# Prompt attention by query rows with row maxima, its three groups merged from a DRAM scratch, and one work list for TensorE

## The chip, the cores and the metric

The kernel runs on the eight cores of one Trainium2 chip. Every core executes the same program on its own share of the tokens, and no core waits for another inside the program. The metric is device time in microseconds of the slowest core. A core has TensorE (PE, with its weight loads as PEld), VectorE (DVE), ScalarE (ACT), GpSimd (POOL) and SyncE (SP); each executes its own list of instructions in order, and they wait for each other on semaphores. DMA transfers are issued by SP (plain ones) and by POOL (those that cast float32 to bfloat16 on the way) and run on 16 DMA engines.

## What is computed

One layer of a hybrid decoder, for a prompt group (4 sequences of 4096 tokens, half a sequence to a core) and a sample group (128 sequences of 8 new tokens over a past of 2048, 16 sequences to a core). A core holds 2048 prompt rows and 128 sample rows. Cut to what matters:

```python
z  = x @ w_in                        # conv B, C, h | q, k, v of three head groups | branch gates
yc = B * causal_depthwise_conv3(C * h)
for window, dil in ((128, 1), (512, 4), (2048, 16)):
    # rotary q, k; each query sees itself and 128 positions behind it, dil apart; 4 heads of 64
    o, lse = attention(q, k, v)
ya = sum_g exp(lse_g) * o_g / sum_g exp(lse_g)      # head by head
m  = sig(gc) * (yc @ w_conv_out) + sig(ga) * (ya @ w_attn_out)
x1 = LN(alpha * x + m @ w_o)
x2 = LN(alpha * x1 + relu(x1 @ w_up)**2 @ w_down)
```

The outputs are also the new key and value windows. For the sample group these are mostly the old caches moved by 8 rows, which the kernel copies from DRAM to DRAM (`COPIES`, 96 transfers, most of about 1 MB).

## The kernel before

All order is written out by hand: `pe_program`, `act_program`, `dve_program`, `pool_program` and `sp_program` each issue their engine's list, and an object `B` records in the order of PE which PSUM bank a step takes and which semaphore frees it. Tokens come in five blocks (`BLOCKS`: four of 512 prompt rows, one of 128 sample rows). The stages follow one another:

`pe_prev` projects the keys and values of the rows that lie ahead of the core's share, groups 2, 1, 0. Then for each group `pe_qkv` projects q, k and v, and `pe_attn` walks over units of one key block and two heads: `pe_scores` (L517) computes scores with the keys as rows, two banks each, ACT takes the exponential (L777) without a maximum, DVE multiplies by a 0/1 mask (L967), and PE sums the values (L546) and, with a tile of ones, the denominators (L548) into the same bank. All three groups are added, unnormalised, into one tile `UD` (L781, L976). At the end ACT and DVE divide (L740, L742, L939).

`pe_conv` projects the convolution's columns for four channel blocks; between its steps stand the sample group's scores (`pe_sample_scores`, L568), exponentials, transposes and value sums (L598) in batches of four sequences. Its keys and values, `kc` and `vc`, are loaded by POOL (L1185, L1188) into three and five buffers. `pe_gates` is a loop of eight feature blocks by five token blocks with four products each, PSUM in a ring of eight banks. `pe_out` does the output product, first norm, feed-forward and second norm. Rotations (`dve_rope`, `pool_rope`) read q and k from PSUM; DVE makes four products, POOL two sums. SP issues a DRAM copy at chosen steps of PE (`copy_at`, L1246): 3 in the front, 32 in the attention, 20 in the convolution, 16 in the gates, 25 in the output stage. `proj` (L448) is the helper of all projections.

## Time and profile before

| | us |
|---|---|
| median of 3 runs (1629.77 to 1632.71) | 1630.01 |
| profiled execution | 1629.21 |
| its span, slowest core (others from 1619.9) | 1628.2 |
| PE busy | 1229.5 |
| DVE busy | 680.3 |
| ACT busy | 452.1 |
| POOL busy | 220.1 |

The span runs from the first to the last instruction of the slowest core; the profiled execution's own time is 1.0 us more. Busy time is that of one engine and says nothing of when it works, so the stages are read one by one. PE's clock is the mean share of full speed that was granted; 1 is 2.4 GHz and 0.5 is 1.2 GHz. A DMA share near 1 means that all 16 engines are occupied.

### The profile page before, as it was taken

How to read it: one execution, taken by the hardware profiler on the slowest of the kernel's cores; microseconds unless marked ns; L12 is line 12 of the kernel's file. 1: busy time of each engine (PE TensorE's matmuls, PEld its weight loads, DVE VectorE, ACT ScalarE, POOL GpSimd, SP SyncE). 2: the span in 40 equal slices, each digit the busy share in tenths (PEclk: the TensorE clock that was granted, in tenths of full speed). 3: DMA queues.
4: the chain of work that ended last, by engine and by line, in shares of the span. 5: the costliest groups of instructions: out<-in, count | busy, mean ns of one | idle time of the engine just before them, and what ended most of it. 6: DMA issues, size and time to landing. Idle time of an engine off the chain costs nothing.

```text
span 1628.2 us, 22657 instructions; the slowest of 8 cores (1619.9 to 1628.2 us)
## 1 busy us (share of the span) xinstructions
PE 1229.5 (76%) x7248; PEld 615.5 (38%) x7248; DVE 680.3 (42%) x1163; ACT 452.1 (28%) x972; POOL 220.1 (14%) x194
## 2 busy tenths in 40 slices
PE   3639688796844565647466399989899999999994
PEld 1415345353311232323233144434444444444442
DVE  0205253551342122221213044588546535535888
ACT  0103424313352011111112033356431231232442
POOL 3205041050001010101000000044200000000234
PEclk9869577595556777877778699999999999999997
DMA  9991203382328999999939744363564775221012
GB/s 182 159 184 42 58 25 91 103 181 83 103 78 131 159 161 163 175 161 160 153 71 168 154 130 129 122 188 131 104 121 95 146 142 108 62 52 27 39 79 104
DMA packets 60549, 192.27 MB, mean 118 GB/s; under 512 B 5586, under 2 KB 44882, under 8 KB 55444
## 3 DMA queue, kind: packets, MB, share of 16 engines
q0 software_dynamic: 44736, 72.09, 31.9%
q1 hardware_dynamic: 15700, 118.72, 27.2%
q8 instruction: 65, 1.06, 0.3%
q14 instruction: 48, 0.39, 0.1%
HBM read 247.61 MB, written 102.57 MB: 215 GB/s over the span
## 4 chain that ended last, share of the span: by engine, by line
PE 60%; DMA 17%; issue 6%; another core or an unknown queue 6%; DVE 5%; ACT 4%; POOL 1%; DVEq 0%; ACTq 0%; POOLq 0%; SPq 0%
PE ps L716 14%; PE ps L702 14%; PE ps L448 14%; DMA arena<-kc 10%; PE ps L517 4%; PE ps L546 3%; DMA arena<-wqk 3%; DMA arena<-xpt 3%; PE ps L682 3%; PE ps L652 2%; PE ps L490 2%; PE ps L598 2%; DMA v2048p<-arena 1%; DVE arena L967 1%
## 5 line engine op out<-in xcount | busy, mean ns | idle before, releaser
L448 PE MATMUL ps<-arena 128*128 128x512 bf16 (+2 forms) x1760 | 351.6, 359 | 131.8 <-DMA arena<-wcv 61.3
L448 PEld LDWEIGHTS ps<-arena 128*128 128x128 bf16 x1760 | 161.2, 103 | 309.2 <-issue 167.1
L702 PE MATMUL ps<-arena 128*128 128x512 bf16 (+1 forms) x1280 | 242.4, 348 | 1.2 <-ACT arena L896 0.9
L716 PE MATMUL ps<-arena 128*128 128x512 bf16 x1088 | 240.3, 381 | 3.8 <-DVE arena L1111 2.9
L1123 DVE TENSOR_TENSOR arena<-ps,arena 128x512 f32<-128x512 f32 x238 | 162.7, 690 | 36.4 <-DVE arena L1123 30.4
L702 PEld LDWEIGHTS ps<-arena 128*128 128x128 bf16 x1280 | 114.9, 98 | 122.8 <-issue 3.2
L716 PEld LDWEIGHTS ps<-arena 128*128 128x128 bf16 x1088 | 106.4, 98 | 131.4 <-issue 6.6
L906 ACT ACTIVATE arena<-ps 128x512 f32<-128x512 f32 (+1 forms) x160 | 82.1, 529 | 250.1 <-PE ps L702 250.0
L1111 DVE TENSOR_TENSOR arena<-arena 128x512 bf16<-128x512 f32 (+1 forms) x80 | 52.0, 650 | 152.6 <-ACT arena L906 152.6
L1056 DVE TENSOR_TENSOR arena<-ps,arena 128x512 f32<-128x512 f32 (+1 forms) x80 | 48.5, 612 | 151.6 <-ACT arena L859 121.4
L546 PE MATMUL ps<-arena 128*64 128x128 bf16 x384 | 66.9, 307 | 56.5 <-DVE arena L967 55.9
L967 DVE TENSOR_TENSOR arena<-arena 128x256 bf16<-128x256 bf16 (+1 forms) x138 | 45.7, 347 | 148.3 <-ACT arena L777 145.6
L568 PE MATMUL ps<-arena 128*32 128x512 bf16 (+1 forms) x128 | 38.9, 442 | 78.3 <-DMA arena<-kc 78.3
L777 ACT ACTIVATE arena<-ps 128x128 bf16<-128x128 f32 (+1 forms) x276 | 71.5, 321 | 87.7 <-PE ps L517 85.9
L859 ACT ACTIVATE arena<-ps,arena 128x512 f32<-128x512 f32 (+1 forms) x80 | 49.7, 623 | 158.8 <-PE ps L448 153.6
L517 PE MATMUL ps<-arena 32*128 32x128 bf16 (+1 forms) x552 | 88.8, 384 | 3.8 <-ACT arena L764 3.6
L652 PE MATMUL ps<-arena 128*128 128x512 bf16 (+1 forms) x160 | 37.6, 359 | 55.7 <-DMA arena<-wg 54.6
L546 PEld LDWEIGHTS ps<-arena 128*64 128x64 bf16 x384 | 36.4, 147 | 111.6 <-issue 111.4
L1235 POOL TENSOR_TENSOR arena<-arena 128x512 bf16<-128x512 f32 (+3 forms) x36 | 40.1, 1115 | 249.9 <-DVE arena L951 249.9
L949 DVE TENSOR_TENSOR arena<-ps,arena 128x512 f32<-128x512 f32 (+1 forms) x36 | 22.1, 614 | 116.7 <-PE ps L448 96.4
L824 ACT COPY arena<-ps 128x512 f32<-128x512 f32 (+1 forms) x20 | 10.4, 521 | 217.2 <-PE ps L448 217.2
L548 PE MATMUL ps<-arena 128*64 128x128 bf16 x384 | 69.2, 313 | 0.0
(114 smaller groups left out, 1260.6 us busy)
## 6 DMA issues: line engine op xcount, KB each, us to landing
kv512s<-c SPq DMA_DIRECT2D x16, 1008.0 KB, 7.1
kv2048s<-c SPq DMA_DIRECT2D x16, 1008.0 KB, 12.1
arena<-kc POOLq DMA_DIRECT2D x16, 832.0 KB, 42.6
arena<-vc POOLq DMA_DIRECT2D x16, 832.0 KB, 42.1
arena<-xm SPq DMA_DIRECT2D x17, 512.0 KB, 5.3
y<-arena SPq DMA_DIRECT2D x17, 512.0 KB, 2.7
arena<-wup POOLq DMA_DIRECT2D x8, 1024.0 KB, 13.8
arena<-wdn POOLq DMA_DIRECT2D x8, 1024.0 KB, 25.3
```

The costliest lines, as they stand in the source:

```text
L448: m = pe.matmul(ps[B.bank(key)][:, 0:n], w[:, kc, :], xsrc[:, kc, tok], start=(kc == 0), stop=(kc == KC - 1))
L517: m = pe.matmul(ps[B.bank(key)][:, 0:ncols], ksrc[32 * h:32 * h + 32, hf, ksl], qT[32 * h:32 * h + 32, hf, qsl], start=(hf == 0), stop=(hf ...
L546: pe.matmul(bank[0:64, h * 128:(h + 1) * 128], vsrc[:, h * 64:(h + 1) * 64], P[:, hh, qi * 128:(qi + 1) * 128], start=first, stop=(not is_ ...
L548: m = pe.matmul(bank[64:128, h * 128:(h + 1) * 128], ones64, P[:, hh, qi * 128:(qi + 1) * 128], start=first, stop=(not is_prev), skip_grou ...
L652: m = pe.matmul(ps[B.bank(key)][:, 0:n], Wc[:, c, fs], ycT[:, c, t0:t0 + n], start=(c == 0), stop=(c == 3))
L702: m = pe.matmul(ps[B.bank(x)][:, 0:n], wup_t[G % 2][:, kc, fi * 128:(fi + 1) * 128], x1B[bi][:, kc, :], start=(kc == 0), stop=(kc == KC - 1))
L716: m = pe.matmul(ps[B.bank(key)][:, :], hid[G % 2][bi][:, fi, tt % 4 * 128:tt % 4 * 128 + 128], wdn_t[G % 2][:, fi, hf * 512:(hf + 1) * 512 ...
L777: act.activation(P[:, hh, 0:ncols], ps[B.bank(key)][:, 0:ncols], AF.Exp, scale=SCALE).then_inc(S["ex"], 1)
L906: act.activation(r[:, 0:n], ps[B.bank(x)][:, 0:n], AF.Relu).then_inc(S["rl"], 1)
L967: dve.tensor_tensor(P[:, 0:2, 0:ncols], P[:, 0:2, 0:ncols], m.unsqueeze(1).broadcast_to([128, 2, ncols]), ALU.mult).then_inc(S["mk"], 1)
L1111: dve.tensor_tensor(hid[G % 2][bi][:, fi, :], r[:, 0:n], r[:, 0:n], ALU.mult).then_inc(S["sqd"], 1)
L1123: dve.tensor_tensor(X1[tt][:, cs], ps[B.bank(key)][:, :], X1[tt][:, cs], ALU.add).then_inc(S["acc"], 1)
```

## The change

The prompt attention is turned round: scores have queries as rows. A unit `U` is two tiles of 128 queries of one group, eight units to a group, 24 in all. Its steps are `S` (scores of two heads for both tiles, on top of an additive mask that an identity matmul writes first; two banks), a row maximum on DVE (`dve_max`), `E` (exponential on ACT with the negative maximum as bias), `T` (eight PE transposes of the probabilities, copied by ACT for the first tile and by DVE for the second) and `O` (value sums with a column of ones beside each head, 65 columns). The unnormalised rows, denominators and maxima of groups 0 and 1 are stored to a DRAM scratch (`rows_d`), those of group 2 stay in `U2`. At `yw` SP loads the scratch back with another arrangement of the rows, DVE works out the weights of the groups, POOL and DVE multiply and add, and the steps `ya` transpose the result for the gates.

PE follows one list, `SEQ`. Between the steps of a unit stand projections (units 0 to 14) or convolution steps (units 16 to 23; what is left comes after `yw`). Projections and convolution use two PSUM banks, 6 and 7, that ACT or DVE empty; q and k are first copied to SBUF by ACT and rotated from there. ACT, DVE, POOL and SP walk over the same list. Group 0 comes first; the rows ahead of the core's share come between its units. Rotation tables arrive block by block in three buffers.

The sample attention moves from the convolution to the gates (`GS`): score steps, transposes and value sums between gate steps, in batches of seven gate steps. `KTc` has two buffers instead of three, `Vc` four instead of five. The gates use banks 4, 6 and 7 in turn; the sample rows' attention product (`gx`) comes at the end of the stage. `Wo` and the first feed-forward weights are issued after the last sample step. The convolution's states are kept in another layout, without transposes. DRAM copies: 24 in the units, 16 in the convolution, none in the gates, 7 in the first norms, 49 in the feed-forward.

```diff
+    rows_d = [nc.dram_tensor("rows%d" % g, [TP, 264], F32, kind="Internal").ap() for g in range(2)]
...
+        head = proj_items(0, 0) + prev_items(0, 0) + proj_items(0, 1)
+        fill = proj_items(0, 2) + proj_items(0, 3) + proj_items(0, 4)
+        for bi in range(4):
+            fill += prev_items(2, bi)
+        fill += prev_items(1, 0)
+        for bi in range(NB):
+            fill += proj_items(1, bi)
+        for bi in range(NB):
+            fill += proj_items(2, bi)
+        fill += [("v", 2, p) for p in range(8)]
+        conv = []
...
+        def unit_steps(U, src, per):
+            debt = 0.0
+            steps = [("S", U, 0)], [("E", U, 0), ("S", U, 1)], [("E", U, 1)], []
+            if U > 0:
+                steps[1].append(("T", U - 1, 0))
+                steps[2].append(("O", U - 1, 0))
+                steps[2].append(("T", U - 1, 1))
+                steps[3].append(("O", U - 1, 1))
+            for st in steps:
+                SEQ.extend(st)
+                debt = gap(src, per / 4 + debt)
+
+        total = sum(cost(x) for x in fill)
+        for U in range(16):
+            unit_steps(U, fill, total / 16 if U < 15 else 1e9)
+        for U in range(16, 24):
+            unit_steps(U, conv, 7.0)
+        SEQ += [("T", 23, 0)]
+        gap(conv, 1.7)
+        SEQ += [("O", 23, 0), ("T", 23, 1)]
+        gap(conv, 1.7)
+        SEQ += [("O", 23, 1)]
+        SEQ.append(("yw",))
+        SEQ += conv
+        SEQ += [("ya", c) for c in range(4)]
+
...
+        pr = [6, 7]
+
+        def pbank():
+            pr.reverse()
+            return pr[1]
...
+        GS = []
         for f in range(8):
             for bi in range(NB):
-                m = f * NB + bi
-                B.add(("g1", f, bi), B.ring(8), "mx", 3 * m + 1)
-                B.add(("g2", f, bi), B.ring(8), "mx", 3 * m + 2)
-                B.add(("g3", f, bi), B.ring(8), "sg", 2 * m + 1)
-                B.add(("g4", f, bi), B.ring(8), "sg", 2 * m + 2)
-                if f == 0 and bi < 3:
-                    (add_tp, add_pv, add_sy)[bi](3)
+                k = NB * f + bi
+                GS.append(("g", f, bi))
+                bt, j = k // 7, k % 7
+                if j == 0 and 0 < bt <= 4:
+                    GS.append(("pv", bt - 1))
+                if bt < 4 and j in (0, 1, 3, 5):
+                    GS.append(("ss", 4 * bt + (0, 1, 3, 5).index(j)))
+                if bt < 4 and j == 6:
+                    GS.append(("tp", bt))
+                if j == 1 and 0 < bt <= 4:
...
+                mask = mk if first[0] and not first[1] else mk[:, 0 if first[0] else 1, :].unsqueeze(1).broadcast_to([128, 2, 256])
+                pe.matmul(ps[h].rearrange("p (t k) -> p t k", t=2), identb, mask, start=True, stop=False, skip_group_check=True)
...
+                for hf in range(2):
+                    for c0, c1, src, ksl in segs:
+                        for h in hs_:
+                            m = pe.matmul(ps[h][:, 256 * t + c0:256 * t + c1], qT[s][32 * h:32 * h + 32, hf, q], src[32 * h:32 * h + 32, hf, ksl],
+                                          start=False, stop=(hf == 1), skip_group_check=True, tile_position=(32 * h, 0))
...
+        def pe_turn(x):
+            _, U, t = x
+            pe.wait_ge(S["ex"], 8 * U + 6 + 2 * t)
+            bank_free(x)
+            pbf = ps[4].bitcast(BF16)
+            for h in range(4):
+                for blk in range(2):
+                    c = 2 * h + blk
+                    m = pe.transpose(pbf[:, 128 * c:128 * c + 128], Pr[U % 2][:, t, h, 128 * blk:128 * blk + 128], identb)
+            m.then_inc(S["mm"], 1)
...
+            pe.wait_ge(S["ptd" if t else "pta"], U + 1)
+            bank_free(x)
+            for h in range(4):
+                for blk in range(2):
+                    v = V[:, idx, h, :] if blk else (V[:, idx - DIL[g], h, :] if jj > 0 else Vp[g][:, r, h, :])
+                    m = pe.matmul(ps[5][:, 65 * h:65 * h + 65], PTr[t][:, 2 * h + blk, :], v, start=(blk == 0), stop=(blk == 1), skip_group_check=True)
+            m.then_inc(S["mm"], 1)
+
+        def pe_conv(x):
+            i = x[1]
...
+                    act.wait_ge(S["mm"], B.end(x))
+                    if U > 0:
+                        act.wait_ge(S["mm"], B.end(("O", U - 1, 0)))
+                    act.copy(PTr[0], ps[4].bitcast(BF16).rearrange("p (a b) -> p a b", a=8)).then_inc(S["pta"], 1)
+                elif x[0] == "O" and x[2] == 1:
...
+        def act_exp(x):
+            _, U, hp = x
+            act.wait_ge(S["nb"], 4 * U + 2 * hp + 2)
+            if U >= 2 and hp == 0:
+                act.wait_ge(S["mm"], B.end(("T", U - 2, 1)))
+            for t in range(2):
+                for h in (2 * hp, 2 * hp + 1):
+                    act.activation(Pr[U % 2][:, t, h, :], ps[h][:, 256 * t:256 * t + 256], AF.Exp,
...
+        def dve_max(x):
+            _, U, hp = x
+            dve.wait_ge(S["mm"], B.end(x))
+            k = 4 * U + 2 * hp
+            if k >= 4:
+                dve.wait_ge(S["nb"], k - 2)
+            dve.tensor_reduce(mx8[:, 4 * hp:4 * hp + 4], psall[:, 1024 * hp:1024 * hp + 1024].rearrange("p (a k) -> p a k", k=256), AX.X, ALU.max).then_inc(S["nb"], 1)
...
+        def dve_merge(c):
+            u0, u1, (u2, w2) = weighted(0, c)[0], weighted(1, c)[0], weighted(2, c)
+            dve.wait_ge(S["yw"], 15)
+            dve.tensor_tensor(u2, u2, w2, ALU.mult).then_inc(S["ys"], 1)
+            dve.wait_ge(S["ys"], 2 * c + 1)
+            dve.wait_ge(S["yp"], 2 * c + 1)
+            dve.tensor_tensor(u2, u2, u0, ALU.add).then_inc(S["ys"], 1)
+            dve.wait_ge(S["ys"], 2 * c + 2)
+            dve.wait_ge(S["yp"], 2 * c + 2)
+            dve.tensor_tensor(yat[:, 4 * c:4 * c + 4, :].rearrange("p s (h e) -> p s h e", h=4), u2, u1, ALU.add).then_inc(S["yat"], 1)
 
...
+                if x == ("v", 2, 7):
+                    pool.wait_ge(S["mm"], B.end(x))
+                    pool.wait_ge(S["rope"], 4 * N_ROPE)
+                    pool.wait_ge(S["rpo"], 2 * N_ROPE)
+                    pool.wait_ge(S["ve"], N_VE)
+                    pool.wait_ge(S["kc"], N_KC)
+                    pool.wait_ge(S["mm"], B.end(("O", 14, 1)))
+                    for i in range(2):
+                        pool_wcv(i)
+                if x[0] == "cB" and x[2] == 4 and x[1] < 2:
+                    pool.wait_ge(S["mm"], B.end(x))
+                    pool_wcv(x[1] + 2)
...
+                if x[0] == "yw":
+                    pool.wait_ge(S["mm"], B.end(("O", 23, 1)))
+                    pool_kt(0)
+                if x[0] == "ya":
+                    c = x[1]
+                    if c == 0:
+                        pool.wait_ge(S["yw"], 15)
+                    for g in range(2):
+                        u, w = weighted(g, c)
+                        pool.tensor_tensor(u, u, w, ALU.mult).then_inc(S["yp"], 1)
+            pool.wait_ge(S["mm"], B.end(("ya", 3)))
+            pool.wait_ge(S["yat"], 4)
+            pool_kt(1)
+            for n in range(4):
+                pool_vc(n)
+            pool.wait_ge(S["yc"], 4 * NB)
+            pool.wait_ge(S["d_cst"], 32)
+            pool.dma_start(out=smk, in_=smk_d).then_inc(S["d_smk"], 16)
+            for x in GS:
+                if x[0] == "ss" and x[1] + 2 < NSEQ:
+                    pool.wait_ge(S["mm"], B.end(x))
+                    pool_kt(x[1] + 2)
+                if x[0] == "pv" and x[1] < 3:
+                    for nl in range(4):
+                        pool.wait_ge(S["mm"], B.end(("pv", 4 * x[1] + nl)))
+                        pool_vc(4 * x[1] + 4 + nl)
+                if x[0] == "g" and x[2] == NB - 1 and x[1] < 6:
+                    pool.wait_ge(S["mm"], B.end(("g4", x[1], NB - 1)))
+                    pool_wg(x[1] + 2)
+                if x == ("sy", 3):
                     pool.wait_ge(S["yae"], 16)
-                    pool.wait_ge(S["d_cstp"], 16)
...
                     pool.dma_start(out=Wo, in_=wo.rearrange("p (k c) -> p k c", k=KC)).then_inc(S["d_wo"], 16)
                     pool_up(0)
                     pool_dn(0)
-                pool.dma_start(out=wg_t[f % 2], in_=wg[f].rearrange("p (s k c) -> p s k c", s=2, k=KC)).then_inc(S["d_wg%d" % (f % 2)], 16)
...
+                    if U < 16:
+                        g, u = U // 8, U % 8
+                        sp.wait_ge(S["uod"], U + 1)
...
+                        sp.dma_start(out=dst, in_=row_pair(U)).then_inc(S["d_row%d" % (U % 3)], 16)
+                    if 4 <= U < 16:
+                        copy_at(B.end(x))
+                        copy_at(B.end(x))
...
+                if x[0] == "yw":
+                    sp.wait_ge(S["mm"], B.end(("O", 23, 1)))
+                    sp.wait_ge(S["nb"], 96)
+                    for g in range(2):
+                        sp.dma_start(out=Ug[g], in_=rows_d[g].rearrange("(p s) c -> p s c", s=16)).then_inc(S["d_u%d" % g], 16)
...
                 if x[0] == "u" and x[1] > 0:
-                    if UPN[x] % 4 == 1:
+                    if UPN[x] % 2 == 1:
                         copy_at(B.end(x) - 1)
```

## Rows read from the trace of the kernel before

**Rows 1.** Windows by stage: start:end, length, busy us (count) by engine, clock, DMA share, GB/s.

```profile
0.00:125.00 125.00, 55.38 (x318) 32.86 (x319) 15.56 (x32) 9.11 (x23) 27.17 (x36) 0.82 1.02 172
...
160.00:215.00 55.00, 36.14 (x380) 17.50 (x380) 13.93 (x34) 27.22 (x84) 0.99 (x2) 0.52 0.26 52
...
382.00:470.00 88.00, 66.77 (x506) 27.89 (x506) 31.45 (x80) 30.86 (x137) 0.00 (x0) 0.51 0.30 91
...
470.00:498.00 28.00, 0.00 (x0) 0.00 (x0) 14.59 (x23) 20.81 (x34) 3.72 (x5) 0.50 0.18 44
...
498.00:829.00 331.00, 181.14 (x1039) 92.57 (x1039) 67.29 (x107) 43.42 (x90) 27.75 (x36) 0.75 1.08 163
...
829.00:923.00 94.00, 50.85 (x302) 26.27 (x303) 20.12 (x35) 15.25 (x26) 2.66 (x5) 0.77 0.70 129
...
923.00:1046.00 123.00, 123.00 (x661) 59.23 (x660) 52.71 (x86) 36.85 (x59) 2.12 (x4) 0.99 0.37 112
...
1046.00:1163.00 117.00, 100.86 (x561) 48.32 (x559) 90.35 (x149) 72.52 (x95) 41.08 (x19) 0.97 0.48 149
...
1163.00:1628.20 465.20, 443.45 (x2221) 207.46 (x2218) 278.86 (x446) 136.66 (x251) 49.21 (x29) 0.98 0.43 91
```

**Rows 2.** Chain of waits in order of time: start us, length us, what.

```profile
60.03 48.22 DMA arena<-wqk
...
498.18 45.80 DMA arena<-kc
```

**Rows 3.** Waits of PE by line: us in total, times, longest us.

```profile
PE ps L546 <- DVE arena L967: 55.9, 55, 5.5
```

**Rows 4.** Timeline, PE: start us, us, engine, line, operation, tiles, shapes, count.

```profile
28.45 5.49 PE L448 MATMUL ps<-arena 128*128 128x512 bf16 x16 [28.45 <-DMA arena<-xpt]
...
269.27 0.63 PE L517 MATMUL ps<-arena 32*128 32x256 bf16 x4
...
669.23 1.06 PE L583 MATMUL ps<-arena 128*128 128x128 bf16 x16
...
674.65 6.02 PE L598 MATMUL ps<-arena 128*32 128x257 bf16 x64 [2.64 <-DVE arena L988]
```

**Rows 5.** Chain of waits, steps of PE alone at full clock.

```profile
147.81 11.51 PE ps L490 x104
...
1046.15 13.83 PE ps L682 x64
```

**Rows 6.** Groups by form: tiles, shapes, count; busy us, mean ns; idle before.

```profile
L1217 POOL TENSOR_TENSOR arena<-arena 128x1024 f32<-128x1024 f32 x17 | 42.9, 2522 | 94.4 <-DVE arena L1083 94.4
...
L1083 DVE TENSOR_TENSOR arena<-arena 128x1024 f32<-128x1024 f32 x34 | 45.0, 1324 | 0.6 <-ACT arena L868 0.6
...
L777 ACT ACTIVATE arena<-ps 128x256 bf16<-128x256 f32 x108 | 34.2, 391 | 22.7 <-PE ps L517 21.0 <-PE ps L548 1.7
...
L896 ACT COPY arena<-ps 128x1024 bf16<-128x1024 bf16 x17 | 17.0, 1001 | 0.0
...
L982 DVE TENSOR_REDUCE arena<-ps 128x1 f32<-128x2048 f32 x4 | 9.2, 2291 | 37.2 <-PE ps L571 37.2
...
L787 ACT ACTIVATE arena<-ps,arena 128x2048 bf16<-128x2048 f32 x4 | 7.8, 1947 | 0.0
...
L859 ACT ACT_TABLE_LOAD x1 | 1.3, 1283 | 19.5 <-PE ps L448 19.5
```

**Rows 7.** Timeline, DVE: two starts of the same line, 125 to 133 us.

```profile
126.28 0.69 DVE L949 TENSOR_TENSOR arena<-ps,arena 128x512 f32<-128x512 f32 x1 [0.33 <-POOL arena L1235]
...
129.10 0.69 DVE L949 TENSOR_TENSOR arena<-ps,arena 128x512 f32<-128x512 f32 x1 [0.30 <-POOL arena L1235]
```

**Rows 8.** DMA queues from 498 to 829 us: packets, MB, share of 16 engines.

```profile
q0 software_dynamic: 30255, 32.72, 77.4%
```

**Rows 9.** DMA queues from 1170 to 1600 us, same columns.

```profile
q1 hardware_dynamic: 2160, 24.56, 22.4%
q0 software_dynamic: 1796, 13.01, 19.9%
```

More of the change, by code:

```diff
@@ L1 @@
+import itertools
 import numpy as np
@@ L204, in build_program @@
+        rows = ar.alloc(F32, 6, 264)
+        vst = [ar.alloc(F32, 512) for _ in range(2)]
+        xpT = [ar.alloc(BF16, KC, 512) for _ in range(2)]
         xqT = ar.alloc(BF16, KC, 512)
[L205 to L212 removed]
@@ L213, in build_program @@
-        Pt = [ar.alloc(BF16, 4, 256) for _ in range(2)]
-        ar.free(tabm, UD, qT, kT, Vm, *vst, *Pt)
-        ar.free(*kTp, *Vp, *wqk_t, *wv_t, *rt, *ok)
+        ar.free(xqT, *xpT)
+        qT.append(ar.alloc(BF16, 2, TP))
+        kT.append(ar.alloc(BF16, 2, TP))
+        Vm.append(ar.alloc(BF16, 16, 4, 65))
+        ar.free(qT[1], kT[1], Vm[1], kTp[0], kTp[1], Vp[0], Vp[1], rows, *wqk_t, *wv_t, *tab, *rz, *rt, *ok, *vst)
+        U2 = ar.alloc(F32, 16, 264)
+        wcv_t = [ar.alloc(BF16, 3, KC, 128) for _ in range(2)]
@@ new lines, in build_program, with gap @@
+        SEQ = list(head)
+        def gap(src, us_):
+            while src and us_ > 0:
+                x = src.pop(0)
+                SEQ.append(x)
+                us_ -= cost(x)
+            return us_
+        def unit_steps(U, src, per):
[9 more added lines that the diff above has]
+                debt = gap(src, per / 4 + debt)
@@ new lines, in row_pair, with act_keys @@
+        def row_pair(U):
+            if U >= 16:
+                return U2[:, 2 * (U % 8):2 * (U % 8) + 2, :]
+            return rows[:, 2 * (U % 3):2 * (U % 3) + 2, :]
+        def act_keys(x):
+            r = ROPE[x]
+            n = BLOCKS[x[2]][1] if x[0] == "qk" else min(512, 128 * DIL[x[1]])
+            if r >= 2:
+                act.wait_ge(S["rope"], 4 * (r - 2) + 4)
+            for hf in range(2):
+                act.wait_ge(S["mm"], B.end(x + (hf,)))
+                act.copy(rz[r % 2][:, hf, 0:n], ps[B.bank(x + (hf,))][:, 0:n]).then_inc(S["rz"], 1)
@@ L1299, in sp_program @@
                 sp_xf(k)
-            for f in range(8):
-                copy_at(B.end(("g3", f, 1)))
-                copy_at(B.end(("g3", f, 4)))
             for k in range(3, NT):
```

1452 lines of the change are left out of this document (800 added, 652 removed).

## The prediction

> **What bounds the kernel now.** I read the windows by stage first, since the page's shares (PE 76%) average stages with different limits [rows 1]. Up to 125 us the DMA engines are full and PE is busy for 55 us. In the attention stretches (160 to 215, 382 to 470, and one like them between) PE is busy 66 to 76% of the time but at clock 0.51 or 0.52, which is the 1.2 GHz level. From 498 to 829, convolution and sample attention, DMA is at 1.08 and PE stands for 150 of 331 us. From 829 to 923 the gates stand again; from 923 to 1046 they run with PE full at clock 0.99, and the output stage (1046 to 1628, 582 us) is PE work at 0.97 to 0.98. The chain of waits says what released each stretch: the load of `wqk` for 48 us in the front, loads of `kc` of up to 46 us in the convolution [rows 2]. The waits by line add that PE waits 55.9 us for the mask multiply of the attention (L546), in 55 pieces of at most 5.5 us: a latency chain, no engine at its limit [rows 3]. So about 1046 us, all but the output stage, are bounded by transfers and chains, which is what the change rearranges.
>
> **The change part by part.** I sum the new order: the front up to the last merge transpose (`ya`, 3), then the gates with the sample attention, then the output stage.
>
> *Start.* Before, PE starts at 28.5 us, behind 2 MB of casting loads and 2.5 MB of tables [rows 4]. Now 2.5 MB of casting loads (`wqk`, `wv`, the first block of x) and 1.5 MB of tables stand ahead: 27 us. No DRAM copies run in the first four units.
>
> *PE's list, at the 2.4 GHz level.* 64 matmuls of 512 columns take 13.83 us, 0.216 each; 104 of 256 columns 11.51, 0.111 each [rows 5]. So: 29 projection pairs of 16 x 512 are 100.1; 34 value pairs of 16 x 256 are 60.4 and four single ones 3.5; seven small pairs of 16 x 128 at 0.06 are 6.7; convolution, 48 x 8 x 512 and 12 x 8 x 128, 82.9 + 5.8, and 64 tiny matmuls 2.3: 262 us. Each of the 24 attention units adds four mask matmuls of 512 columns (0.86), 16 score matmuls of 256 columns (four took 0.63 at the low level [rows 4]: 2.5 there, 1.3 at the high one; I take 1.6), 16 transposes (1.06 for 16 [rows 4]) and 16 weighted sums with 65 columns, at most the price of the transposes (1.06): 4.6, in all 110. With 2 for the merge transposes the list is 374 us. The projections are the same as before; new are masks and transposes, gone are the ones-column sums, the 138 mask multiplies and the normalisation (470 to 498 [rows 1]).
>
> *Stalls in a unit.* Take U = 8, t = 0 at its first score step. PE: scores to 1.2, `v` to 3.0, a projection pair to 6.45, second scores and T(7,0) to 8.2. Then O(7,0) waits for ScalarE's copy of T(7,0). ScalarE stands in order: copies of the two projection halves end at 7.25, E(8,0) is four exps whose mean is 0.39 [rows 6] and ends near 8.8, the copy of 1024 columns takes 1.0 [rows 6] and ends at 9.8. So PE waits 1.7, then goes on to 16.3. DVE needs two maxima (2.29 for 2048 columns [rows 6], so 1.15 for 1024, two each unit), 0.7 for a copy and two rotations of 2.8 (two starts of the same line 2.82 apart, with GpSimd between) [rows 7]: about 9.5 of 16 us, hidden. GpSimd's rotations (2.5 each) are hidden too. ScalarE has about 8.5 of 16. Bounds of the stall: 0, if E starts a copy earlier, to 5, if a whole rotation (2.8) stands before the maximum. I take 1.8, nearest to the walk, x 24 = 43 us.
>
> *Single waits in the front.* DVE, ScalarE, GpSimd and SP also run the list in order, so what waits holds up all behind it. The third and fourth `xpT` and the group-1 weights are issued only when buffers fall free, one unit ahead: 9. Clock ramp and x blocks: 5. Value stores through two buffers: 8. U = 15 has no filler left: 2. `wcv` is issued after O(14,1) and wanted by the next unit, 0.8 MB: 8. Sum 32 us, each an estimate from the load rate below.
>
> *The merge.* `yw` makes SP load two 2.16 MB scratch tiles and puts DVE behind them; ScalarE waits behind DVE, PE runs two more projections (two banks) and stands. At 255 GB/s (SP's queue, below) and 3 us of latency 20 us, with some 15 small DVE steps 24, less 3.5: 21. The rest of the convolution (31 us, in the list) hides GpSimd's eight products (2.52 each [rows 6], 20 us). Behind it stand 12 DVE passes of 1024 elements at 1.32 [rows 6] and the last copies: 18.
>
> Front: 27 + 374 + 43 + 32 + 21 + 18 = 515; with 5 for the convolution's change of weights, **520 us**. Before, the same work ended at 829.
>
> *Gates with sample attention.* The loads now have the DMA engines alone (no copies are issued there). In 498 to 829 the casting queue moved 32.72 MB in 77.4% of the time [rows 8]: 128 GB/s when alone. One `kc` or `vc` load (0.85 MB) is then 6.7 us, a batch of eight 53, a `wg` 4.1. `Vc` and the second `KTc` lie where the merge tiles lay, so they are issued after `ya` 3, and `smk` behind them: 5.2 MB, 41 + 3 = 44 us until the first score step; PE has only one gate step (4.75) ahead of it. Then each batch goes in a circle: `vc` of the next batch is issued as `pv` frees the buffers, `kc` number 4b+6 stands behind it, so the third score step of a batch runs 37 us after `pv` (41 with a `wg` between); two gate steps with a clock ramp, the fourth score step, a gate step, maximum 2.3, exp 2.0 and copies: 24 more. Period 61 to 65, I take 63. First `pv` at 44 + 43 = 87, fourth at 278 with the late `wg`, then `pv` 6.0 [rows 4] rounded to 7, eleven gate steps 42, the last eight small products 6: 333. *Table loads.* The first sigmoid after the exps cost a load of 1.28 [rows 6]; now four exps stand among the sigmoids, eight loads, four of them on the circle: 5, bounds 0 and 10. Gates **338 us**, against 217 (829 to 1046) before, but 548 with the convolution.
>
> By the Trainium skill (ScalarE: Activation LUTs, § What ACT_TABLE_LOAD costs) a switch costs 2.66 us with its drain and exp and sigmoid lie in different sets; by that the term would be 11 and the time 6 us longer, and the trace so far shows only the 1.28.
>
> *Output stage.* Same instructions, 582 us [rows 1]. It takes 49 DRAM copies of about 1 MB instead of 18 beyond the seven among the first norms. SP's queue moved 24.56 MB in 22.4% of 430 us, 255 GB/s, and the weights took 19.9% [rows 9]: 49 copies and y are about 59 MB, 233 us, plus 86 is 319 of 430. Each weight load is issued a whole group (59 us) ahead. I take 0; without that cover each of six groups could wait up to 10.
>
> **Sum.** 520 + 338 + 582 = 1440 us of span. The profiled execution took 1629.21 with a span of 1628.2, 1.0 more, and stands 0.8 under the median of 1630.01: **1441 us**.
>
> **Rivals.**
> *A. The clock stays at the low level through the list* (the slower side). The attention stretches stand at 0.51 although no single PE wait there is longer than 5.5 us [rows 1, 3]. If that holds in all units, the 349 us of list behind the head take twice as long and the 43 of stalls vanish: front 826, in all 1747. Level with before is a front of 708, that is 61% of this. Against it: from 1046 to 1163 PE idles 14%, in waits of 1 to 3 us, at 0.97 [rows 1]; the list's idle share is similar and most of it are full projections. The Trainium skill (TensorE: Matmul & The Clock Gate, § A second HAM failure mode) says that a kernel that cycles PSUM banks with short idles between matmul groups falls back repeatedly, and the list's projections have only two banks; the attention stretches agree, the output stage does not. Chance 0.08.
> *B. Longer chains:* 5 instead of 1.8 in each unit, +77: 1518. For it: four engines in order and two banks. 0.16.
> *C. Sample loads at the old pace.* 16 sequences took from 498 to 829 [rows 1], 20.7 each: 44 + 331 + 48 = 423, +85: 1526. For it: other cores use the same memory. Against: 20 copies shared that stretch. 0.15.
> *D. Loads keep up with PE:* PE's own gate work is 152 + 10 + 16 x 1.73 + 24 + 10 = 224, so 44 + 224 = 268: 1371. 0.09.
> *E. Copies delay weights:* 6 x 10: 1501. 0.04.
> *F. No change,* by several of these together: 0.02.
>
> **How the numbers follow.** The forecast with its own spread (unit stalls 0 to 2.5, period 58 to 68: 1395 to 1480) has 0.46. The range takes in B, C, E and D's edge: 1370 to 1560, leaving out A, F and tails. 0.2% is about what a measurement of this kernel can tell from none. Faster: 0.46 + 0.16 + 0.15 + 0.09 + 0.04 = 0.90; same 0.02; slower 0.08.
>
> **What would show it.** The last `ya` transpose at 520 and the first `wo` matmul at 858; clock above 0.9 between 55 and 430; O's first wait in each unit near 1.8; PE waits for `smk` once, some 40, and for `kc` once a batch, about 15; eight table loads in the gates; no waits for `wup` or `wdn`. The forecast is wrong if the clock column reads 0.5 in the units, if DVE rather than ScalarE releases most waits there, or if the casting queue alone stays under 100 GB/s.

## The result, and the profile after

The changed kernel takes **1541.34 us** (median; before, in the same runs, 1630.64): 0.9448 of before, with a 95% interval of 0.9429 to 0.9467. The forecast was 1441. The direction was right and the time lies in the range, but of the 189 us that were forecast 89 came. The profiled execution took 1540.79 us, its span is 1539.8. By stage, from the last instruction of the step that ends each one:

| | forecast | measured | off by |
|---|---|---|---|
| front, to the last `ya` transpose | 520 | 548.0 | +28 |
| gates with sample attention, to the first `wo` matmul | 338 | 338.8 | +1 |
| output stage | 582 | 653.0 | +71 |

The windows of the slowest core after the change, with the columns of [rows 1]; the first three are the stages of the table behind the start, then pieces of them:

```profile
27.30:548.00 520.70, 392.46 (x3106) 232.80 (x3146) 282.39 (x399) 220.34 (x455) 114.17 (x93) 0.87 0.67 138
548.00:886.80 338.80, 244.14 (x1422) 126.79 (x1445) 93.00 (x148) 86.38 (x127) 31.50 (x41) 0.86 0.74 111
886.80:1539.80 653.00, 544.06 (x2721) 255.55 (x2774) 370.46 (x595) 208.80 (x343) 90.53 (x48) 0.93 0.71 139
54.00:217.00 163.00, 145.52 (x1218) 92.96 (x1228) 102.64 (x144) 79.88 (x172) 56.61 (x48) 0.97 0.55 130
284.00:318.00 34.00, 17.33 (x150) 10.68 (x144) 7.82 (x12) 10.96 (x25) 1.10 (x2) 0.62 0.78 159
318.00:345.00 27.00, 0.57 (x16) 0.56 (x18) 1.46 (x3) 0.28 (x2) 0.00 (x0) 0.50 0.88 147
456.00:481.00 25.00, 3.15 (x14) 1.27 (x13) 0.57 (x2) 0.21 (x1) 0.53 (x1) 0.64 1.04 249
1003.00:1331.00 328.00, 325.80 (x1627) 154.12 (x1658) 172.42 (x257) 82.07 (x158) 6.34 (x12) 1.00 0.95 158
1331.00:1392.00 61.00, 0.15 (x1) 0.00 (x0) 0.69 (x1) 0.60 (x1) 0.00 (x0) 0.52 0.98 161
```

In the units (54 to 217) PE is busy 89% of the time at clock 0.97; in the attention stretches of before it was 66 to 76% at 0.51 or 0.52 [rows 1]. That is where the front gains; no run takes one part of the change back alone, so what the list, the clock and the new place of the sample attention give each is not shown. Two stretches stand out on the other side: 284 to 345, the way from the units into the convolution, and 1331 to 1392, where PE does nothing for 61 us in the middle of the output stage, with DMA at 0.98. Before, that stage had no such hole [rows 1].

The waits of PE by line after the change (us in total, times, longest), and the longest steps behind the start of its chain of waits that are not PE's own (start us, us):

```profile
PE ps L843 <- DMA arena<-wup: 60.9, 1, 60.9
PE ps L725 <- DMA arena<-kc: 40.4, 3, 14.5
PE ps L560 <- DMA arena<-xmt: 27.3, 1, 27.3
PE ps L560 <- ACT arena L996: 26.2, 4, 24.4
PE ps L718 <- DMA arena<-smk: 23.3, 1, 23.3
PE ps L560 <- DMA arena<-wcv: 23.0, 1, 23.0
PE ps L682 <- ACT arena L876: 21.0, 7, 12.7
PE ps L705 <- DVE arena L1264: 15.8, 4, 7.1
PE ps L740 <- ACT arena L1006: 15.5, 4, 3.9
PE ps L682 <- DVE arena L1124: 15.3, 9, 3.4
```

```profile
284.38 15.12 DMA v2048p<-arena
318.25 26.29 DMA arena<-stc
...
456.26 24.17 DMA arena<-rows
...
553.65 31.34 DMA arena<-smk
...
642.52 27.05 DMA arena<-kc
...
707.18 27.39 DMA arena<-kc
...
772.96 27.16 DMA arena<-kc
...
1331.15 60.69 another core or an unknown queue
```

The wait of 60.9 us is for `wup` of group 7, the last group of the feed-forward; the chain calls it an unknown queue. `smk` and `kc` are the waits that the forecast had in the gates. L996 is ScalarE's copy that empties a bank of the convolution; behind `yw` it stands until the scratch is there, so its 24.4 us are that load (`rows` in the chain). `stc` and `wcv` are the loads of the convolution, and `v2048p` is a store of values that holds a buffer.

### The profile page after: what moved, and what is told of

Its sections match the earlier page's. It is cut to its first block, busy times and chain, and to the rows that moved or that the text cites. A ratio compares the mean times of both kernels' runs of the same rounds, so it can differ in the third digit from the quotient of the medians.

```text
span 1539.8 us, 22221 instructions; the slowest of 8 cores (1497.6 to 1539.8 us)
## 1 busy us (share of the span) xinstructions
PE 1180.7 (77%) x7248; PEld 615.2 (40%) x7364; DVE 746.3 (48%) x1150; ACT 515.5 (33%) x924; POOL 245.8 (16%) x200
## 4 chain that ended last, share of the span: by engine, by line
PE 64%; DMA 14%; DVE 6%; issue 5%; ACT 5%; another core or an unknown queue 4%; POOL 1%; DVEq 0%; SPq 0%; ACTq 0%; POOLq 0%
PE ps L560 17%; PE ps L857 15%; PE ps L843 15%; DMA arena<-kc 5%; PE ps L615 3%; PE ps L823 3%; PE ps L653 2%; DMA arena<-smk 2%; DMA arena<-stc 2%; PE ps L725 2%; DMA arena<-xmt 2%; PE ps L757 2%; DMA arena<-rows 2%; PE ps L798 1%
## 5 line engine op out<-in xcount | busy, mean ns | idle before, releaser
L560 PE MATMUL ps<-arena 128*128 128x512 bf16 (+2 forms) x1704 | 347.6, 352 | 106.0 <-DMA arena<-xmt 27.3
L843 PE MATMUL ps<-arena 128*128 128x512 bf16 (+1 forms) x1254 | 241.7, 349 | 63.7 <-DMA arena<-wup 60.9
L560 PEld LDWEIGHTS ps<-arena 128*128 128x128 bf16 x1760 | 155.7, 101 | 263.2 <-issue 129.9
L857 PE MATMUL ps<-arena 128*128 128x512 bf16 x1065 | 240.4, 383 | 10.5 <-DMA arena<-wdn 4.7
L843 PEld LDWEIGHTS ps<-arena 128*128 128x128 bf16 x1280 | 115.2, 98 | 184.9 <-issue 66.4
L857 PEld LDWEIGHTS ps<-arena 128*128 128x128 bf16 x1088 | 106.5, 98 | 138.4 <-issue 14.7
L1312 DVE TENSOR_TENSOR arena<-ps,arena 128x512 f32<-128x512 f32 (+1 forms) x40 | 24.5, 612 | 155.2 <-PE ps L798 127.3
L1163 DVE TENSOR_REDUCE arena<-ps 128x4 f32<-128x1024 f32 x48 | 58.5, 1218 | 54.2 <-PE ps L653 54.2
L960 ACT ACTIVATE arena<-ps,arena 128x256 bf16<-128x256 f32 x192 | 75.5, 483 | 23.7 <-DVE arena L1169 20.7
L615 PE MATMUL ps<-arena 128*128 128x256 bf16 x576 | 72.9, 283 | 3.1 <-ACT arena L912 3.0
L1052 ACT ACTIVATE arena<-arena 128x1024 f32<-128x1024 f32 x34 | 42.2, 1241 | 84.4 <-DVE arena L1351 84.3
L1504 POOL TENSOR_TENSOR arena<-arena 128x1024 f32<-128x1024 f32 x17 | 43.1, 2534 | 163.3 <-DVE arena L1355 163.3
L615 PEld LDWEIGHTS ps<-arena 128*128 128x128 bf16 x576 | 59.9, 116 | 11.7 <-issue 6.0
L725 PE MATMUL ps<-arena 128*32 128x512 bf16 (+1 forms) x128 | 33.0, 387 | 40.4 <-DMA arena<-kc 40.4
L823 PE MATMUL ps<-arena 128*128 128x512 bf16 x266 | 61.7, 385 | 0.6 <-DVE arena L1326 0.4
L912 ACT COPY arena<-ps 128x512 f32<-128x512 f32 (+1 forms) x72 | 37.6, 527 | 63.1 <-PE ps L560 61.0
L1492 POOL TENSOR_TENSOR arena<-arena 128x1024 f32<-128x1024 f32 x17 | 40.0, 2353 | 111.5 <-DVE arena L1355 111.5
```

The costliest lines, as they stand in the source:

```text
L560: m = pe.matmul(ps[B.bank(key)][:, 0:n], w[:, kc, :], xsrc[:, kc, tok], start=(kc == 0), stop=(kc == KC - 1))
L615: m = pe.matmul(ps[B.bank(x)][:, 256 * v:256 * v + 256], src[:, kc, tok], w[:, kc, :], start=(kc == 0), stop=(kc == KC - 1))
L725: pe.matmul(ps[q][rw, 0:c], Qbd[:, g, hf, n, :], kt[:, hf, 512 * q:512 * q + c], start=False, stop=(hf == 1), skip_group_check=True, tile_ ...
L823: m = pe.matmul(ps[B.bank(key)][:, :], mix[:, f, k % 4 * 128:k % 4 * 128 + 128], Wo[:, f, hf * 512:(hf + 1) * 512], start=(f == 0), stop=( ...
L843: m = pe.matmul(ps[B.bank(x)][:, 0:n], wup_t[G % 2][:, kc, fi * 128:(fi + 1) * 128], x1B[bi][:, kc, :], start=(kc == 0), stop=(kc == KC - 1))
L857: m = pe.matmul(ps[B.bank(key)][:, :], hid[G % 2][bi][:, fi, tt % 4 * 128:tt % 4 * 128 + 128], wdn_t[G % 2][:, fi, hf * 512:(hf + 1) * 512 ...
```

## The experiments

Each ratio is to the kernel before, as the 0.9448 above; the changed kernel is the starting point of every edit.

### The output stage without its copies

```diff
             for x in FM:
                 if x[0] == "u" and x[1] > 0:
-                    if UPN[x] % 2 == 1:
-                        copy_at(B.end(x) - 1)
-            while left:
-                copy_at(B.end(("u", 7, 0, 0)))
+                    pass
```

> The changed kernel without the 49 DRAM copies of the feed-forward (those cache rows are not written). Theory 1, backlog: the copies, one about every 6 us of PE's list, ask for more than the DMA engines give beside the weights; a queue of copies builds up (they land 70 to 110 us after issue), and the one weight load with a short lead, wup of group 7 (issued at 1300.6, wanted at 1331), lands 91 us after issue. Without copies it lands in 10 to 15 us, the 60.9 us wait and the 4.7 us for wdn vanish, the clock does not fall: output stage 582 to 585 us as before the change, in all about 1470 us. Theory 2, short lead alone: the load stands behind wdn of group 6 on its own queue and its pace is the casting queue's own; then most of the wait stays: 1520 to 1541 us.

0.9037 (0.9010 to 0.9063), span 1469.6: the waits for `wup` and `wdn` are gone, and the output stage is 584.2 us, as before the change (582). Theory 1 holds and theory 2 falls: 69 of the 71 us are the copies' doing.

### The front without its copies, and both without

```diff
-            left = list(COPIES)
+            left = list(COPIES)[40:]
...
-                    if 4 <= U < 16:
-                        copy_at(B.end(x))
-                        copy_at(B.end(x))
...
-                if x[0] == "cB" and x[2] < 4:
-                    copy_at(B.end(x))
```

> The changed kernel without the 24 copies in the units and the 16 in the convolution (those cache rows are not written); the 49 of the feed-forward stay. Theory 1 for the front: copies on SP's queue delay what shares the engines with them, the stores of values (12.7 us wait at unit 15), the first wcv (23 us wait, 26 us from issue to landing for 0.77 MB) and with it the convolution's clock; without copies wcv lands about 10 us after issue and the stores wait under 5: the front ends 20 to 30 us earlier, in all about 1515 us. Theory 2: the waits come from when the loads can be issued (their buffers fall free at the end of unit 14), not from the copies: the front ends at most 8 us earlier, 1533 to 1541 us.

0.9243 (0.9223 to 0.9263), 1506.52 us. The last `ya` transpose ends at 518.9 instead of 548.0; `wcv` lands 8 to 14 us after its issue instead of 16 to 29, and the wait for it falls from 23.0 to 8.3 us. Theory 1 again.

> The changed kernel without the copies in units, convolution and feed-forward (89 of 96; those cache rows are not written). Leaving out the 40 of the front took 35 us off, the 49 of the feed-forward 71 us. If all that the forecast missed is what copies do to other transfers, the two add up: 1541 less 71 less 35, 1435 us, front end near 523, first wo matmul near 858, output stage 582. If copies only stand in for another limit (a load that is late anyway), the gains overlap: 1455 us or more.

1443.34 us, 0.8814 (0.8781 to 0.8847). The front ends at 520.1, the first `wo` matmul starts at 857.3, and the output stage takes 584.2 us. The forecast had 520, 858 and 582. The time is 8 us over the 1435 at which the two savings add up, and under the 1455 at which they would overlap. So without the copies in these stages (89 of 96) the sum comes out, and 97 of the 100 us missed are what the copies do to the other transfers: 28 in the front, 69 in the output stage. Inside the front and the gates errors cancel, which is told below.

### Why copies cost that much: packets in turn

The DMA queues of the changed kernel from 1035 to 1300 us (packets, MB, share of 16 engines; median us to landing), and the loads of `wup` over the whole execution:

```profile
DMA packets 2163, 43.62 MB, mean 165 GB/s; under 512 B 640, under 2 KB 640, under 8 KB 640
...
q1 hardware_dynamic: 1072, 35.51, 70.2%
q0 software_dynamic: 1072, 7.86, 29.0%
...
kv2048s<-c SPq DMA_DIRECT2D x13, 1008.0 KB, 70.6
arena<-wdn POOLq DMA_DIRECT2D x5, 1024.0 KB, 60.2
arena<-wup POOLq DMA_DIRECT2D x4, 1024.0 KB, 63.5
```

```profile
L1507 POOL DMA_DIRECT2D arena<-wup x8: 528/528/573, 841.9 to 1300.6; - x8
...
  PE ps L843: 60.9, 1
...
DMA to landing us min/median/max: 9.9/52.2/91.2
```

Both queues moved exactly 1072 packets. A copy packet is on average 35.51 MB / 1072 = 33 KB and takes 0.702 x 265 x 16 / 1072 = 2.78 us of one engine; a weight packet is on average 7.3 KB (counted in bfloat16, as it lands) and takes 1.15. These are means of two kinds: of the copies' packets 544 are of 63 or 64 KB and take 5.45 us each, and 528 are of 4 bytes and take 0.02; of the weights' 960 are of 8 KB (1.28 us) and 112 of 4 bytes. If every engine takes one of each in turn, a weight load (144 packets: nine loads were 1296 in the run without copies) is nine pairs on each engine, 9 x 3.93 = 35 us, and the two loads of a group 71 us, where PE uses a group up in 59. In turn thus means two packets of a load to each large one of a copy. The trace shows this lag grow: the loads of `wdn` issued at 1035.5, 1094.3, 1153.0, 1211.8 and 1271.2 landed after 37.6, 48.7, 60.2, 72.0 and 83.4 us, 11.5 more each time. `wup` of group 6, issued at 1241.2, took 80.4 and was there 9 us before it was wanted; `wup` of group 7, issued at 1300.6 and wanted at 1331, took 91.2. By the Trainium skill (DMA: Bandwidth & Descriptors, § SWDGE vs HWDGE vs iDMA) transfers issued by GpSimd and those issued by SP feed different queues inside a DMA engine, and it takes the queues in turn; the equal counts agree. A test of it leaves every byte and every place of issue as it is and makes the packets shorter (for this it also moves a copy's rows in another order, which no run takes apart from it):

```diff
                     o, i = left.pop(0)
+                    if o.shape[0] == 512:
+                        o, i = [a.rearrange("(a b q) c -> b a (q c)", a=2, q=4) for a in (o, i)]
```

> The changed kernel with its copies where and when they were; only those of 512 rows (three of four in the feed-forward) are written as rows of 8 KB (four cache rows) in another order of the loops, so that they move in packets of 8 KB instead of 33. From 1035 to 1300 us both DMA queues moved 1072 packets: the engines alternate, one copy packet of 33 KB (2.77 us) to one weight packet of 7.3 KB (1.15 us). A weight load has 144 packets, nine on each engine, so it takes nine such pairs, 35 us, two loads 71 us where a group of the feed-forward lasts 59; the landing times of wdn rise by 11.5 us a group (37.6, 48.7, 60.2, 72.0, 83.4). Theory A, alternation by packet: with copy packets a quarter as long a pair takes some 1.9 us, a load 17 us; loads land within 30 us of their issue however long the queue of copies is, wup of group 7 is not waited for; the copies end later instead: 1475 to 1495 us. Theory B, bytes: what counts is the bytes that both queues ask for, and packets of another size change nothing: 1530 to 1545 us. If packets of 8 KB move copies much slower, the end of the copies sets the time: over 1545 us.

```profile
q1 hardware_dynamic: 3581, 32.55, 62.7%
q0 software_dynamic: 1296, 9.44, 32.2%
...
arena<-wdn POOLq DMA_DIRECT2D x5, 1024.0 KB, 24.7
arena<-wup POOLq DMA_DIRECT2D x4, 1024.0 KB, 25.2
```

1500.91 us, 0.9206 (0.9187 to 0.9225). This view is the same as the one above, for this kernel. The weights now move 1296 packets where they moved 1072, against 3581 of the copies; their loads land in 24.7 and 25.2 us (median) and no longer later from group to group; PE does not wait for `wup` at all. From its first packet to its last a load takes 14 to 21 us (theory A: 17; in the changed kernel 265 us for 7.4 loads, 36 each), and meanwhile the copies' queue moves 1.06 to 1.43 packets for each one of the load, so nearly in turn. Theory A holds, theory B falls. The time is 6 us over theory A's range: the copies end later, PE waits 6.7 us for `wdn` of group 7, and once 14.0 us where a store of y (36 us in the chain) stands behind copies.

### Spacing the copies out

```diff
-                    if UPN[x] % 2 == 1:
+                    if UPN[x] % 3 == 1 or (x[1] > 5 and UPN[x] % 3 == 0):
```

> The changed kernel with all its copies, but those of the feed-forward issued at every third instead of every second up step of groups 1 to 5 (33 instead of 49) and the other 16 at two of three up steps of groups 6 and 7. Theory 1, backlog: 33 copies of 1 MB in 297 us are 112 GB/s, just under the 121 GB/s that were delivered there beside the weights (39.7 MB in 328 us), so no queue is left when wup of group 7 is issued; it lands within 30 us and PE waits under 5 us: about 1475 us. Theory 3, the total decides: the same bytes have to pass, and the last phase pays in waits for wdn or at its end what the load saves: 1520 to 1541 us.

1514.63 us, 0.9293 (0.9271 to 0.9315), between the two theories. `wup` landed within 27 us and was not waited for; but copies were thick again at groups 6 and 7, and `wdn` of group 7 took 46.2 us and cost 28.1. (The 33 copies go out in some 265 us, not 297, so at 1 MB each their rate was 125 GB/s, not 112.) The next run paused there (`sp_y` stores one tile of y):

```diff
-                    if UPN[x] % 2 == 1:
-                        copy_at(B.end(x) - 1)
+                    k = UPN[x]
+                    if (k <= 110 and k % 3 == 1) or (k > 128 and k % 3 != 0):
+                        copy_at(B.end(x) - 1)
+                if x[0] == "d" and x[1] == 7 and x[2] >= 3:
+                    sp_y(x[2] - 3)
```

> The changed kernel with all its copies; in the feed-forward 30 of the 49 at every third up step up to step 110, none from there until the loads of wup and wdn of group 7 have landed, 19 at two of three up steps from step 129 on, with the stores of y between them. The run with even spacing had moved the wait from wup (60.9 us) to wdn of group 7 (28.1 us, landing 46 us after issue), because its copies came thick where that load was under way. Theory 1, backlog: with a pause around both loads neither waits over 5 us; the output stage takes 582 to 590 us, in all about 1475 us. Theory 3, the total decides: the last phase pays with late stores of y: 1500 us or more.

```profile
1410.21 36.74 DMA y<-arena
...
1457.81 30.10 DMA y<-arena
```

1513.65 us, 0.9228 (0.9174 to 0.9283). No weight load was waited for (70.00 us of PE in the 70 from 1330 to 1400), but the chain of waits of this run, above, has two stores of y behind the 19 late copies. Theory 1 is right about the weights, and theory 3 about the end: a transfer that is moved out of one load's way stands in the way of the next one that something waits for.

### The order of the copies in the front

```diff
             left = list(COPIES)
+            left = left[16:32] + left[0:16] + left[32:]
```

> The changed kernel with the list of copies in another order only: the 16 of 1 MB of the middle cache at units 4 to 11, the 16 small ones (0.25 MB, which the changed kernel issues at units 4 to 11) at units 12 to 15 and in the first half of the convolution. Without any copies in units and convolution the front had ended 29 us earlier (wcv landed in 9 instead of 22 us, the wait for value stores and most of the wait for wcv were gone). Theory 1 for the front, size and place: it is the copies of 1 MB in flight at units 13 to 16 that delay the stores and wcv; with small ones there the front ends 15 to 25 us earlier: about 1520 us. Theory 2, any copies do it (their number, or 1 MB copies ahead delay tables and stores as much): within 8 us of 1541.

1534.41 us, 0.9384 (0.9344 to 0.9424): the front ends at 546.9, one us earlier. The wait for `wcv` is halved (11.1 us), but the chain has stores of keys and values in their place, `k2048p` 19.1 us at 247 and `vnew` 17.9 at 273, among the 1 MB copies that now go out at units 9 to 11. Theory 1 missed, and theory 2 held (7 us): the place alone does not save it.

### The gates: what stands ahead in GpSimd's queue

The gates came out as forecast, so these two ask whether the terms are what bounds them.

```diff
-            pool_kt(1)
-            for n in range(4):
-                pool_vc(n)
             pool.wait_ge(S["yc"], 4 * NB)
             pool.wait_ge(S["d_cst"], 32)
             pool.dma_start(out=smk, in_=smk_d).then_inc(S["d_smk"], 16)
+            pool_kt(1)
...
                     pool_kt(x[1] + 2)
+                    if x[1] < 2:
+                        pool_vc(2 * x[1])
+                        pool_vc(2 * x[1] + 1)
```

> The changed kernel with the load of smk ahead of kt 1 and the first four vc, and those vc behind the first two score steps (kt 2, vc 0 and 1, kt 3, vc 2 and 3). At the 146 GB/s that the casting queue moved in the gates, smk (0.9 MB) lands 10 us after the last transpose of ya instead of 31, and the first batch's loads (7.9 MB with kt 1 to 3) end some 57 us after it. Theory G, the circle of each batch bounds the gates: the first value sums start some 18 us earlier (at 615 instead of 633), the period of 64 to 68 us stays, the whole gets 15 to 18 us shorter: about 1524 us. Theory L, the loads' total bounds the gates: what is gained ahead is waited for at the next kc, and the time stays within 4 us of 1541. The output stage, its 60.9 us wait among it, is unchanged in both.

1513.16 us, 0.9279 (0.9251 to 0.9308), 28 less. The gates take 311.2 us (555.8 to 867.0) instead of 338.8; PE no longer waits for `smk`. Theory G, with more than its 18 us: the period shrank a little too (62.3, 62.1 us between the first three `pv`).

```diff
                     pool_kt(x[1] + 2)
+                    if x[1] % 4 < 2:
+                        for n in range(2):
+                            pool_vc(4 * (x[1] // 4) + 2 * (x[1] % 4) + n)
-                if x[0] == "pv" and x[1] < 3:
-                    for nl in range(4):
-                        pool.wait_ge(S["mm"], B.end(("pv", 4 * x[1] + nl)))
-                        pool_vc(4 * x[1] + 4 + nl)
```

> The changed kernel with smk ahead as in the run before (1513 us), and in every batch of the sample attention the kc of its third and fourth sequence issued ahead of two vc each, instead of behind four vc. The waits for kc of some 12 to 14 us stand in each batch because kc number 4b+2 is queued behind four vc (23 us at 146 GB/s), which are wanted only 60 us later. Theory G, order in the queue: these waits vanish, three or four batches get 12 us shorter, period 64 to 68 down to some 53: gates 35 us shorter than with smk alone, about 1478 us. Theory L, the loads' total (8 loads of 5.8 us and a wg, 50 us a batch) with the circle of maximum, exponential and copies bounds it: waits move to the next kc or vc, at most 8 us gained: 1505 to 1513 us.

1485.09 us, 0.9074 (0.9037 to 0.9111). Gates 279.6 us (551.2 to 830.8), `pv` at 613.6, 665.7, 719.2 and 776.0: a period of 52 to 57 us. PE's waits for `kc` fall from 36.8 us in the run before to 9.1. Theory G: it was the order in the queue, `kc` behind four `vc` that nobody needed yet.

### A version that beats both

The edits of the run before, `sp_y` from above, and:

```diff
+            left = left[16:26] + left[0:14] + left[26:46] + left[14:16] + left[46:]
...
+                if x[0] == "cC" and after_yw and extra:
+                    extra -= 1
+                    copy_at(B.end(x))
...
+            for m in (("g4", 6, 4), ("g4", 7, 1), ("g4", 7, 4)):
+                copy_at(B.end(m))
...
-                if k % 2 == 0:
+                if k % 3 != 2:
                     copy_at(B.end(("wo", k - 3, 0)))
...
+                    if k % 7 in (0, 2, 4) and k < 116:
+                        copy_at(B.end(x) - 1)
```

> All together, nothing left out: smk and kc ahead of vc as in the run before (1485 us, 56 less than the changed kernel), and the copies spread by what each stretch has free: at units 4 to 8 two of 1 MB each, at units 9 to 15 small ones, 16 in the convolution and four behind the load of the scratch, three in the last gate blocks, ten among the first norms, 39 in groups 1 to 5 of the feed-forward at three of seven up steps, none from there on, and the stores of y between the last steps. Theory 1, backlog: 39 copies in some 240 us are 163 GB/s instead of 187, the rate that the engines gave beside the weights, so the queue is short when wup and wdn of group 7 are issued: output stage 585 to 595 us; front some 15 us shorter; in all 1400 to 1425 us. Theory 3, the total decides: the DMA engines are busy for the same bytes, and waits turn up in the front or among the first norms: 1450 us or more.

1401.36 us, 0.8598 (0.8557 to 0.8639), as theory 1 has it: the front ends at 527.8, the output stage takes 597.2 us, 2 over what was expected, with 8.2 us of wait left for a `wup`. The run beside it differs in the last condition, `(k <= 111 and k % 8 in (0, 3, 6)) or (k > 128 and k % 4 == 1)`:

> As the kernel run beside it, but of the 39 copies of the feed-forward 34 at three of eight up steps up to step 111 (142 GB/s) and five at every fourth up step from 129 on, among the stores of y. Theory 1: no backlog at all, wup and wdn of group 7 land within 20 us, the stores of y wait little: 1400 to 1420 us, and up to 10 us less than the other. If stores of y behind even five copies hold up the end (the run with 19 there had waits of 37 and 30 us for them), this one is slower than the other by 5 to 20 us.

**1391.34 us, 0.8524 (0.8505 to 0.8544)**, all of the computation kept. From 1035 to 1300 PE is busy for 265 of 265 us with DMA at 0.74, and `wup` and `wdn` land in 8 to 34 us. That is 10 less than the other, as much as theory 1 allowed, and 9 under its range in all; no store of y was waited for behind the five late copies. Both versions change several things at once, so what each place of the copies gives is not shown. The same with copies in 8 KB packets:

> The fastest kernel so far (1391 us) with the same 8 KB packets for copies of 512 rows. Theory A: its loads land within 34 us already and hardly anything waits for them, so 1380 to 1392 us at best from wcv and kc loads; if packets of 8 KB slow the copies, the stores of y and the front's loads get later and it loses 5 to 20 us.

1389.68 us, 0.8530 (0.8513 to 0.8547): no difference. The loads of the feed-forward land sooner (17 to 19 us, median, from 955 to 1220; 27 to 29 in the run before), but PE waited for none of them before either.

## Why the prediction was right in part, step by step

- **Start.** 27 forecast, PE starts at 27.3.
- **PE's list, 374.** PE is busy for 392 us of the front (397 without copies; a few records can be missing), 18 to 23 more. An estimate that weights the busy time of each 10 us with the clock granted there gives 368 us (373 without copies), so the list was right at the full level and the surplus is the clock, above all where it fell after a long wait, as from 284 to 318 (0.62); from 54 to 284 it was 0.95 to 0.97.
- **Stalls in a unit, 43.** The two O steps waited 21.0 + 15.3 us in all, of which 12.7 is a store of values: 23.6, so the term was too high by 19, which cancels the list's surplus. And its releaser was named wrong: of those 23.6 us ScalarE (L876) released 8.3, DVE (L1124, the copy for the second tile) 15.3. The forecast had said that DVE as the main releaser would speak against it; it was so, with smaller waits. Without copies, too, PE's busy time came out 23 us over the list and its waits 23 under the terms for them, so that the front's 520 was met there is luck in part.
- **Single waits, 32.** Here the front missed. `wcv`, 8 forecast, cost 23.0 and, with the clock at 0.50 behind it, a further 3.9 at L974; the value stores, 8 forecast, 12.7; `xpT` 0.6 instead of 9. The loads were priced as if alone on the engines; with 8 copies of 1 MB issued at units 12 to 15, they were not. Without copies `wcv` cost 8.8.
- **Merge.** `yw` 21 forecast, 24.4 measured (21.9 without copies). The 3 us of latency in this term, and in that for `smk`, stand in no row; alone, a load of 1 MB landed in 8.0 us, and its packets took 6.3 of them. Tail 18: 19.9 from the last convolution step (528.1) to the last transpose.
- **Gates, 338.** Measured 338.8. That the sum is met to 1 us is luck: its parts are off by -7, +5, +8 and -5. The first score step came 37 us after the front (44 forecast), the first `pv` 85 (87), the periods are 64, 66 and 68 (63), the fourth `pv` 284 (278), the rest 55 (55, and 5 for tables). `smk` was waited for once, 23.3; `kc` three times, 40.4 in all. The casting queue moved 29.49 MB in 66.8% of the 302 us from 585, 146 GB/s, faster than the 128 taken.
- **Table loads.** Nine in the gates instead of eight, 1.28 us each. ScalarE's timeline after the change (start us, us) has one of them between a sigmoid and an exponential:

```profile
620.56 0.69 ACT L1041 ACTIVATE arena<-ps,arena 128x512 f32<-128x512 f32 x1 [1.90 <-PE ps L560]
621.26 1.28 ACT L1006 ACT_TABLE_LOAD   x1
622.56 1.97 ACT L1006 ACTIVATE arena<-ps,arena 128x2048 bf16<-128x2048 f32 x1
```

  From the sigmoid's end (621.25) to the exponential's start (622.56) are 1.31 us. By the Trainium skill (ScalarE: Activation LUTs, § What ACT_TABLE_LOAD costs) a switch costs 2.66 us with its drain; this trace does not agree, and the lower price of the sum was the right one.
- **Output stage, 582.** This is the step that failed: "Each weight load is issued a whole group (59 us) ahead. I take 0." The term of 0 measured 69 us (653.0 with the copies, 584.2 without). It failed in two ways. First the lead: the loads of groups 2 to 6 are issued some 88 us ahead of their first use, which hid the growing lag, but the last two groups are interleaved, so `wup` of group 7 has only one down product ahead of it, 1300.6 to 1331. The short lead alone costs nothing: before the change the same load, issued at 1458.1 and wanted some 30 us later, landed in 8.4. Second the price: the engines' time for the copies was taken at the 255 GB/s of [rows 9] and spread over 430 us, while 49 copies are issued in the 260 us from 1035 to 1295 and move at 191 GB/s of the engine time that they take, beside weights at 102. The place was right (rival E), the price was not: not six waits of up to 10 us but one of 60.9, which all groups before it had built up, 4.7 for `wdn`, and the clock behind them.
- **Rivals.** A: the clock did not stay low; by the Trainium skill (TensorE: Matmul & The Clock Gate, § A second HAM failure mode: psum-queue depth-cycling) TensorE's short idles between groups of matmuls that cycle through PSUM banks made it swing between its levels in another kernel; in these units, with two banks, the trace agrees, at a small price: from 54 to 284 us the clock fell to 0.50 three times for 3.4 us and once for 6.8, and the mean stayed at 0.96. B, C and D did not come: stalls of 1 us a unit; 16 to 17 us a sequence and not 20.7; and `kc` waited for in three batches of four, so the loads did not keep up with PE either. E came, six times dearer per wait.

## What to carry to other kernels

A load's lead is the time to its first use in the actual order, buffer by buffer, not the usual distance: look for the one with the shortest, here 30 us where the others had 88. Price background copies by what they do to the loads beside them in the stretch in which they are issued, packets against packets, not by bytes over the stage. And a queue issued in order has a best order: what is wanted next goes first, and this was worth 56 us here without a byte less.

## What the runs showed of the hardware

Two DMA queues that were both full moved the same number of packets, 1072 and 1072, at a mean of 33 KB and 7.3 KB; the queue with the small ones got 18% of the bytes, counted as they land. With copies in 8 KB packets the ratio while a load was under way was 1.06 to 1.43 to 1, and the loads of weights landed in 25 us instead of 60 with the same bytes. Alone, the same loads landed in 8.0 us (run without copies). The copies also ran slower than before, at 191 GB/s of their engine time. The 255 of [rows 9] is not their rate: it is a mean with the stores of y, whose packets of 4 KB ran at 403; the copies alone ran at 230 there. What makes 191 of 230 is not explained by these runs: the engines or the memory that the cores share may set it, and no run separates them.
